# The squares of the feed-forward norms are added on GpSimd and summed over the partitions by one matmul

## What was changed

In the FFN norms ScalarE makes the squares in two instructions of four blocks each. GpSimd adds the eight bf16 blocks in fp32: three additions of 1024 columns and one of 512, whose output is bf16 (SQS). One matmul then sums over the partitions. The step "sum" is one place after "sq" in the common order, and "stat" one place after "sum"; GpSimd takes it in its in-order queue among the weight loads. The norms of the two mixers stay as they were.

```diff
--- before.py
+++ after.py
@@ -103,7 +103,10 @@
     def pre(ji):
         for sb in range(2):
             n = k.norm("ht", (ji, sb))
+            k.SUMMED.add(n)
             yield ("sq", n, "x", (ji, sb))
+            yield None
+            yield ("sum", n)
             yield None
             yield ("stat", n)
             yield None
@@ -166,6 +172,43 @@
     k.nc.scalar.activation(out=k.SQ[n % 2][:, :, :], in_=src, func=AF.Square).then_inc(*k.s("sq").inc(n))
 
 
+def act_square_halves(k, n, src):
+
+    if n >= 2 and n - 2 in k.SUMMED:
+        k.act.wait_ge(*k.s("sqsum")(n - 2))
+    for half in range(2):
+        kcs = slice(4 * half, 4 * half + 4)
+        k.nc.scalar.activation(out=k.SQ[n % 2][:, kcs, :], in_=src[:, kcs, :],
+                               func=AF.Square).then_inc(*k.s("sqh").inc((n, half)))
+
+
+def pool_square_sum(k, n):
+
+    pool, add = k.pool, k.nc.gpsimd.tensor_tensor
+    sq, two, sig = k.SQ[n % 2], k.SQ2, k.s("sqadd")
+    pool.wait_ge(*k.s("sqh")((n, 0)))
+    if n - 1 in k.SUMMED:
+        pool.wait_ge(*k.s("sqsum")(n - 1))
+    add(out=two[:, :, :], in0=sq[:, 0:2, :], in1=sq[:, 2:4, :], op=ALU.add).then_inc(*sig.inc((n, 0)))
+    pool.wait_ge(*k.s("sqh")((n, 1)))
+    pool.wait_ge(*sig((n, 0)))
+    add(out=two[:, :, :], in0=two[:, :, :], in1=sq[:, 4:6, :], op=ALU.add).then_inc(*sig.inc((n, 1)))
+    pool.wait_ge(*sig((n, 1)))
+    add(out=two[:, :, :], in0=two[:, :, :], in1=sq[:, 6:8, :], op=ALU.add).then_inc(*sig.inc((n, 2)))
+    pool.wait_ge(*sig((n, 2)))
+    if n - 2 in k.SUMMED:
+        pool.wait_ge(*k.s("stat")(n - 2))
+    add(out=k.SQS[n % 2][:, :], in0=two[:, 0, :], in1=two[:, 1, :], op=ALU.add).then_inc(*k.s("sqsum").inc(n))
+
+
+def pe_stat_summed(k, n):
+    k.pe.wait_ge(*k.s("sqsum")(n))
+    if n >= 2:
+        k.pe.wait_ge(*k.s("std")(n - 2))
+    k.nc.tensor.matmul(k.PS[6 + n % 2][:, :], lhsT=k.ones_m[:, :], rhs=k.SQS[n % 2][:, :], start=True,
+                       stop=True).then_inc(*k.s("stat").inc(n))
+
+
 def pe_stat(k, n):
     k.pe.wait_ge(*k.s("sq")(n))
     if n >= 2:
@@ -193,7 +236,9 @@
 
 def pool_ffn(k, order):
     for st in order:
-        if st[0] == "up" and st[4] == 0:
+        if st[0] == "sum":
+            pool_square_sum(k, st[1])
+        elif st[0] == "up" and st[4] == 0:
             _, ji, g, jj, _ = st
             w = (ji * 2 + g) * 11 + jj
             if w >= 3:
@@ -215,7 +260,7 @@
     pe, mm = k.pe, k.nc.tensor.matmul
     for st in order:
         if st[0] == "stat":
-            pe_stat(k, st[1])
+            pe_stat_summed(k, st[1])
         elif st[0] == "up":
             _, ji, g, jj, sb = st
             i = up_index(ji, g, jj, sb)
@@ -262,10 +307,10 @@
                     act.wait_ge(*k.s(f"xin{tok // 512}")("all"))
                 elif ji in (4, 5):
                     act.wait_ge(*k.s("xadd")((ji - 2, sb, 3)))
-                act_square(k, n, k.XT[:, :, tok:tok + 512])
+                act_square_halves(k, n, k.XT[:, :, tok:tok + 512])
             else:
                 act.wait_ge(*k.s("ysum")(down_index(ji, 1, 7, sb)))
-                act_square(k, n, k.YT[:, :, sb * 512:(sb + 1) * 512])
+                act_square_halves(k, n, k.YT[:, :, sb * 512:(sb + 1) * 512])
         elif st[0] == "std":
             act_std(k, st[1])
         elif st[0] == "up":
@@ -1717,6 +1762,7 @@
         self.pool, self.sp = Eng(nc.gpsimd), Eng(nc.sync)
         self.n_barrier = {}
         self.RSTD_USE, self.AN_USE, self.SHARED_BANK = [], [], {}
+        self.SUMMED = set()
         self.n_tiles = 0
 
     def norm(self, signal, key):
@@ -1793,6 +1839,8 @@
         k.WIN = [t("WIN", [128, 8, 256], BF16) for _ in range(3)]
         k.WOUT = [t("WOUT", [128, 11, 128], BF16) for _ in range(3)]
         k.SG = [t("SG", [128, 512]) for _ in range(2)]
+        k.SQ2 = t("SQ2", [128, 2, 512])
+        k.SQS = [t("SQS", [128, 512], BF16) for _ in range(2)]
 
     with ExitStack() as es:
         t = place(es)
```

## What the kernel has to compute

```python
def rmsnorm(x, g):
    xf = x.astype(jnp.float32)
    y = xf * lax.rsqrt(jnp.mean(xf * xf, axis=-1, keepdims=True) + NORM_EPS)
    return (y * g.astype(jnp.float32)).astype(x.dtype)

def swiglu(x, w_in, w_out):          # D_MODEL 1024, D_FF 2816
    gate, up = jnp.split(x @ w_in, 2, axis=-1)
    return (jax.nn.silu(gate) * up) @ w_out

    x = x + FFN_HALF * rmsnorm(swiglu(rmsnorm(x, ffn1_pre_g), ffn1_w_in, ffn1_w_out), ffn1_post_g)
    x = x + rmsnorm(mixer(rmsnorm(x, mix_pre_g)), mix_post_g)
    x = x + FFN_HALF * rmsnorm(swiglu(rmsnorm(x, ffn2_pre_g), ffn2_w_in, ffn2_w_out), ffn2_post_g)
```

## Baseline

| | |
|---|---|
| measured times | 3912.33 and 4271.92 us (median 4092.12) |
| profiled execution | 3916.68 us, its span 3915.6 us (slowest of 8 cores; 3899.6 to 3915.6) |
| mean granted TensorE clock, by core | 0.912 to 0.918 |
| PE busy | 3259.8 us, 83% |
| DVE, ACT busy | 1703.3 us (44%), 1774.0 us (45%) |
| POOL busy | 517.7 us, 13% |
| matmuls of the norms, L174 | 256, mean 447 ns, 75.2 us busy |

### Its profile

The page is one execution under the profiler, slowest core; times in us unless marked ns, Lnnn a source line. Parts: engine busy times, 40 slices in busy tenths (PEclk is TensorE's granted clock), DMA queues, the critical chain, the costliest instruction groups (busy, mean ns, idle before and its releaser), DMA issues.

```text
span 3915.6 us, 61956 instructions; the slowest of 8 cores (3899.6 to 3915.6 us)
## 1 busy us (share of the span) xinstructions
PE 3259.8 (83%) x22640; PEld 1493.0 (38%) x22640; DVE 1703.3 (44%) x2714; ACT 1774.0 (45%) x2223; POOL 517.7 (13%) x663
## 2 busy tenths in 40 slices
PE   6999955478776699999999977789788755599997
PEld 2444422155554244444444433334233211144443
DVE  2123265467764422322324133466666665312413
ACT  2313146556553413231332214578899999313221
POOL 0000022243442000000000000120200100000000
PEclk9999987678776899999999988889999999799998
DMA  6446450000003135444445425445222200144643
GB/s 135 74 77 118 74 107 1 9 3 3 3 3 89 37 58 86 68 73 78 71 71 85 69 45 107 86 74 102 58 56 61 50 27 12 30 70 74 121 78 84
DMA packets 109014, 247.36 MB, mean 63 GB/s; under 512 B 28208, under 2 KB 34864, under 8 KB 108720
## 3 DMA queue, kind: packets, MB, share of 16 engines
q0 software_dynamic: 58336, 180.38, 28.6%
q1 hardware_dynamic: 50384, 63.02, 5.1%
HBM read 398.55 MB, written 25.17 MB: 108 GB/s over the span
## 4 chain that ended last, share of the span: by engine, by line
PE 68%; ACT 10%; DVE 10%; issue 8%; DMA 2%; POOL 1%; DVEq 0%; SPq 0%; ACTq 0%; POOLq 0%
PE ps L229 15%; PE ps L234 15%; PE ps L249 15%; PE ps L962 3%; ACT ATT L1072 3%; ACT E L1054 2%; PE ps L1356 2%; PE ps L1388 2%; PE ps L174 2%; PE ps L953 2%; DVE ACC L1159 1%; PE ps L704 1%; PE ps L970 1%; PE ps L1007 1%; PE ps L999 1%
## 5 line engine op out<-in xcount | busy, mean ns | idle before, releaser
L313 DVE TENSOR_TENSOR ACTT<-SG,ps 128x512 bf16<-128x512 f32 x352 | 242.0, 688 | 1159.3 <-PE ps L234 1096.7
L276 ACT ACTIVATE SG<-ps 128x512 f32<-128x512 f32 x352 | 210.3, 597 | 1070.4 <-PE ps L229 1070.2
L229 PE MATMUL ps<-HT,WIN 128*128 128x512 bf16 x2816 | 670.0, 381 | 9.9 <-DVE HT L300 9.9
L234 PE MATMUL ps<-HT,WIN 128*128 128x512 bf16 x2816 | 668.4, 380 | 0.0
L249 PE MATMUL ps<-ACTT,WOUT 128*128 128x512 bf16 x2816 | 610.6, 379 | 0.1
L229 PEld LDWEIGHTS ps<-HT,WIN 128*128 128x128 bf16 x2816 | 276.4, 98 | 346.2 <-issue 17.0
L234 PEld LDWEIGHTS ps<-HT,WIN 128*128 128x128 bf16 x2816 | 276.5, 98 | 335.5 <-issue 5.9
L249 PEld LDWEIGHTS ps<-ACTT,WOUT 128*128 128x128 bf16 x2816 | 275.5, 98 | 332.6 <-issue 0.6
L1072 ACT ACTIVATE ATT<-ps 128x1024 bf16<-128x1024 f32 (+1 forms) x288 | 277.9, 965 | 85.8 <-PE ps L1007 85.7
L1064 ACT ACTIVATE SP<-E 128x1024 bf16<-128x1024 f32 (+1 forms) x288 | 290.9, 1010 | 41.5 <-ACT E L1054 2.1
L1054 ACT ACTIVATE E<-ps 128x1024 f32<-128x1024 f32 (+1 forms) x288 | 279.5, 971 | 44.7 <-PE ps L990 44.7
(11 more groups left out here) (241 smaller groups left out, 3843.8 us busy)
## 6 DMA issues: line engine op xcount, KB each, us to landing
WIN<-l_ffn_w_in POOLq DMA_DIRECT2D x176, 512.0 KB, 6.3
WOUT<-l_ffn_w_out POOLq DMA_DIRECT2D x128, 352.0 KB, 5.5
WQ<-l_w_qk POOLq DMA_DIRECT2D x32, 512.0 KB, 5.4
XT<-xT SPq DMA_DIRECT2D x32, 256.0 KB, 12.1
xt_spill<-XT SPq DMA_DIRECT2D x32, 256.0 KB, 3.0
XT<-xt_spill SPq DMA_DIRECT2D x32, 256.0 KB, 7.3
WQ<-l_w_v POOLq DMA_DIRECT2D x16, 512.0 KB, 5.8
WOS<-l_w_out POOLq DMA_DIRECT2D x32, 256.0 KB, 3.9
```

What stands on the lines that cost most here:

```text
L229: m = mm(k.PS[i % 2][:, :], lhsT=win[:, kc, 0:128], rhs=ht[:, kc, cols], start=(kc == 0), stop=(kc == 7))
L234: m = mm(k.PS[2 + i % 2][:, :], lhsT=win[:, kc, 128:256], rhs=ht[:, kc, cols], start=(kc == 0), stop=(kc == 7))
L276: nc.scalar.activation(out=k.SG[i % 2][:, :], in_=k.PS[i % 2][:, :], func=AF.Silu).then_inc(*k.s("silu").inc(i))
L313: nc.vector.tensor_tensor(out=k.ACTT[:, jj, sb * 512:(sb + 1) * 512], in0=k.SG[i % 2][:, :], in1=k.PS[2 + i % 2][:, :], op=ALU.mult).then_ ...
```

## A guess before measuring

TensorE was taken to bound the feed-forward stages, its matmuls back to back. 3917 us plus 197 for overlapped and 70 for exposed norms gave about 4180 us, range 4105 to 4265.

## Timing with the edit

Run time went up by 6.9%.

The kernel takes 4187.37 us (median of 11 runs) against 3917.18 us before (10 runs); the ratio is 1.0688, interval 1.0674 to 1.0702. That is about 270 us slower. In some executions of either kernel, and in most of one experiment's, the four cores of one die run at a lower clock and take longer; the ratios leave such executions out, and of that experiment the other four cores are read.

What follows compares the result with a forecast made beforehand.

Steps and rivals of the forecast that it cites:

- The main cause: Feed-forward stages: GpSimd's in-order queue puts each sum ahead of the next weight load, so the lead of two tiles is lost.
- The 20 overlapped norms: Norms overlapped with feed-forward matmuls: ten waits of 13.1 us, ten of 9.6, less 1.5 us saved each: +197 us.
- the 12 exposed ones: Norms at three stage starts and three ends, two in series: about +5.5 us each, +66 us, 70 in the sum.
- The price of an addition: GpSimd, per norm: seven 512-column additions' worth of work at 1.25 us, 8.8 us; range covers 1.0 to 1.6 us.
- The wait of one overlapped norm: TensorE waits for weights: 13 us if the sum falls between a tile's two items, 9.6 us after the next tile's first.
- "Even with free additions": Overlapped norms: without any addition cost, the square and the load's 6.3 us still reach past when the tile is wanted.
- The term that was mis-sized: Exposed norms: 3.61 + 1.89 us becomes 1.8 + 8.8 + 0.4; the 1.89 us is for eight matmuls.
- a term put at next to nothing: Stage starts: the first weight load comes only after both sums, within the time already counted for the exposed norms.

## Review

### Why the prediction was right, and where its sizes were off

The forecast was 4180 us for a kernel that measured 4187.37 us (3917.18 before). The main cause is as it said: the sums stand in GpSimd's in-order queue ahead of the weight loads. GpSimd waits for ScalarE's squares and then adds for 8.0 to 9.3 us while buffers for the weights (WIN) are free, the loads lose their lead of two tiles, and TensorE waits 190.9 us for WIN, where it had never waited for it. Shown by the run that only let two loads go ahead of each sum: the wait for WIN went to nothing, and the cost fell from 6.9% to 2.5%, some 170 us, with every addition still made.

That the total came within 7 us is partly luck. The 20 overlapped norms were given 197 us and cost about 220, the 12 exposed ones were given 66 to 70 us and cost about 50, and the two errors have opposite signs.

- **The price of an addition held.** 1.25 us for 512 columns, 8.8 us a norm, was taken from other GpSimd rows (1.07 to 1.71 us). The trace has 2.11 to 2.58 us for 1024 columns and 1.26 to 1.52 for the last 512, from first to last 8.0 to 9.3 us.
- **The wait of one overlapped norm, sized somewhat too long.** 13 us was forecast where the sum falls between the two up steps of a tile: 12.25 us in one norm of the trace (square begun at 313.33, load issued at 323.50, TensorE going on at 330.11), 11.8 us on average. 9.6 us was forecast where it falls one step later: in one norm 3.52 for the sum and 6.04 for the load, 9.56 us, and 9.0 us on average. Over 20 norms the waits come to about 208 us (190.9 less 19 at the three stage starts, plus 36 for the sums) against 227 forecast, mainly because loads landed sooner in the stage with two FFNs.
- **The clock, missing from the sum.** During such a wait the granted clock fell from 1.00 to 0.50, from 2.4 to 1.2 GHz, and the group of eight after it took 3.20 to 3.57 us instead of 1.89. The same 5632 gate and up matmuls were busy 41.5 us longer. This was left out, and it outweighed the waits that were sized too long. The Trainium skill, page "TensorE: Matmul & The Clock Gate", section "HAM oscillation — how this bites in real kernels", describes such swings from waits on DMA; the granted clock of 0.50 in the stretch from 323.60 to 330.00 agrees with its half-rate state.
- **The exposed norms, sized too long.** 66 to 70 us was forecast; with only those 12 norms changed the kernel took 1.3% more, 50 us (39 to 61). The term that was mis-sized took 1.89 us for their eight matmuls. Nine of the 12 groups had run at the low clock, most for 3.57 us, so the single matmul (0.58 us) gave back 30 us where some 18 were counted. The waits for their input grew by 75 us where some 84 were counted. Against this stands a term put at next to nothing, that the first weight load comes only after both sums at a stage start: there TensorE waited 19 us for WIN in the changed kernel, in place of 9.9 us for the normed input (HT).
- **"Even with free additions" TensorE would wait.** So it did: with the waits left in the queue and no addition made, the kernel took 2.0% more, 77 us. TensorE waited 77.1 us for WIN and its gate and up matmuls took 26 us longer at the low clock, while its waits for the squares and for HT became 18 us shorter. The additions lengthen a wait that the order alone makes.
- **Not in the sum: VectorE and GpSimd in each other's way.** With all additions made beside the path the kernel took 0.7% more, 27 us (18 to 37). VectorE's scaling of the input rose from 747 to 1147 ns on average, and the time shows at the starts and ends of the stages, where TensorE's next work stands behind VectorE's. In the changed kernel the additions lie elsewhere against VectorE's work, so their price there can be another. The Trainium skill, page "SBUF — State Buffer", section "Who interferes with whom", says that a VectorE instruction with two SBUF inputs contends with a GpSimd instruction that reads SBUF; VectorE's additions of 0.69 us went to 2.6 us beside the sums in the trace, which agrees.

How the 270 us divide: about 170 us hang on the place of the sums ahead of the loads; about 50 us are the longer chain of the exposed norms; the 47 us between (2.5% less 1.3%) are TensorE's waits for a late sum, 61 us, and 14 us of low clock after them, less 30 us of matmuls saved. The borders are not sharp: the 50 us hold some waits for WIN at the stage starts that loads put first take away too. With the matmul on the sum one up step later as well, the 20 waits for a late sum were gone, and cores 4 to 7 took about 3936 us, against about 3910 us before the change. These 26 us are less than the exposed norms' cost, because the overlapped norms now gain some 17 us and the waits at the stage starts are shorter.

### What to carry to other kernels

An engine that issues loads owns a lead, and any work put in its in-order queue that waits for data of now spends that lead, however idle the engine looks (13% busy here). Before moving work there, find the next load behind it and add up: wait for the input, the work, the landing time; compare with the time at which the data is wanted. If work must go there, put the loads that can already be issued ahead of it, and place its consumer as late as the sum really is.

### What the runs showed of the hardware

- The clock's cost did not follow the length of a single wait: after a wait of 2.50 us the next eight matmuls took 2.97 us in one norm, and after one of 3.61 us they took 1.89 us in the next, in the same kernel. In the run with the additions left out, a wait of 2.23 us was followed by a group of 3.55 us and one of 2.51 us by a group of 1.89.
- VectorE suffered far more than GpSimd where both worked from SBUF. These rows are from the run with the loads first and the matmul one step later, on core 5; VectorE's additions take 2.6 us each (0.69 alone), GpSimd's 2.40 (2.12 alone), and TensorE in the end waits 1.17 us for VectorE:

```profile
316.87 2.40 POOL L197 TENSOR_TENSOR SQ<-SQ,SQ 128x1024 f32<-128x1024 f32 x1
...
317.20 5.14 DVE L404 TENSOR_TENSOR XT<-XT,YT 128x512 f32<-128x512 f32 x2
...
323.08 1.89 PE L296 MATMUL ps<-HT,WIN 128*128 128x512 bf16 x8 [1.17 <-DVE ACTT L375]
```

- Three loads of WIN issued back to back at 323.50 landed 6.4, 8.3 and 10.3 us after their issue, and three at 362.65 after 6.5, 8.4 and 11.5 us; the median of all 176 is 6.5. The first of these bursts' loads was not delayed, the later ones were.
